# A bias of the expert layer, added on chip by VectorE and stored once, in place of a store and adding DMAs

## The diff under test

The store of `x_sb` and the four adding DMAs are gone, with ScalarE's eight copies. TensorE writes the eight pieces to banks 0 to 5, and the last two (6, 7) again to banks 4 and 5. VectorE adds each piece from PSUM to `x_sb` in place: four pieces between the low parts of the first expert's units 0 and 1, two behind the low parts of the first tokens, two behind unit 2. TensorE starts the first expert's hidden bias only when the first four have been added, and computes pieces 6 and 7 inside the first expert's products, behind those of unit 0. The sync queue stores the finished tiles: 0 and 1 behind the load of unit 6, 2 and 3 behind that of unit 7, each as soon as its two adds are done. ScalarE waits for the first two stores before the high part of unit 4, and for the last two before unit 5. VectorE no longer waits for adding DMAs before the second expert.

```diff
@@ mixers, sync queue
-            for t in range(NT):
-                sp.dma_start(out_tiles[:, t, :], x_sb[:, t, :]).then_inc(out_begun, 16)
@@ experts
-        bias_part = [y, hu, sg, hg]
+        def output_bank(j):
+            return banks[j if j < 6 else j - 2][:, :]
@@ sync queue
             for k in range(RAW, KD):
                 load(0, k, w1_rows(0, k), turn0=True)
+                for t in (2 * (k - RAW), 2 * (k - RAW) + 1):
+                    sp.wait_ge(b2_added, 2 * t + 2)
+                    sp.dma_start(out_tiles[:, t, :], x_sb[:, t, :]
+                                 ).then_inc(b2_loaded_then_stored if t < 2 else out_begun, 16)
@@ GpSimd
-            pool.wait_ge(out_begun, 16 * NT)
-            for t in range(NT):
-                pool.wait_ge(b2_copied, 2 * t + 2)
-                pool.dma_start(out_tiles[:, t, :], bias_part[t][:, :], accum_op=ALU.add).then_inc(primed, 16)
...
-            pool.wait_ge(primed, 16 * (NT + 1))
+            pool.wait_ge(b2_loaded_then_stored, 16 * 5)
+            pool.wait_ge(out_begun, 16 * 2)
@@ ScalarE
-            for j in range(6):
-                copy_output_bias(j)
             for half in range(2):
                 upper_half(xh, half, xT_ready, half + 1, xh_set)
-            for j in range(6, 2 * NT):
-                copy_output_bias(j)
-
-            act.wait_ge(out_begun, 16 * NT)
             for i in range(AHEAD, KD):
+                if i == KEPT:
+                    act.wait_ge(b2_loaded_then_stored, 16 * 5)
+                if i == KEPT + 1:
+                    act.wait_ge(out_begun, 16 * 2)
                 split_high(0, i, True)
@@ VectorE
+            def add_output_bias(j):
+                dve.wait_ge(b2_ready, j + 2)
+                part = x_sb[:, j // 2, 512 * (j % 2):512 * (j % 2) + 512]
+                dve.tensor_tensor(part, part, output_bank(j), ALU.add).then_inc(b2_added, 1)
...
-            for i in range(2):
-                split_low(0, i, True)
+            split_low(0, 0, True)
+            for j in range(4):
+                add_output_bias(j)
+            split_low(0, 1, True)
             for half in range(2):
                 lower_half(xl, xh, half, xh_set, half + 1, xl_set)
+            for j in (4, 5):
+                add_output_bias(j)
             dve.wait_ge(rows_stored, 16 * NT)
             for i in range(2, KD):
                 split_low(0, i, True)
+                if i == 2:
+                    for j in (6, 7):
+                        add_output_bias(j)
...
             for i in range(2):
                 split_low(1, i)
-            dve.wait_ge(primed, 16 * (NT + 1))
             for half in range(2):
                 lower_half(xl, xh, half, xh_set, half + 3, xl_set)
@@ TensorE
             def output_bias(j):
                 if j >= 6:
-                    pe.wait_ge(b2_copied, j - 5)
-                pe.matmul(banks[(j + 4) % 6][:, :], gates_T[:, (j // 2) * P:(j // 2 + 1) * P],
+                    pe.wait_ge(b2_added, j - 1)
+                pe.matmul(output_bank(j), gates_T[:, (j // 2) * P:(j // 2 + 1) * P],
                           b2_rows[:, 512 * (j % 2):512 * (j % 2) + 512], start=True, stop=True).then_inc(b2_ready, 1)
@@ TensorE, first_units
+                    if k == 0:
+                        output_bias(6)
+                        output_bias(7)
@@ TensorE, before products_h(0, True)
-            for j in range(6, 2 * NT):
-                output_bias(j)
-            pe.wait_ge(b2_copied, 6)
+            pe.wait_ge(b2_added, 4)
```

More of the change, by code:

```diff
@@ L140, in build @@
         bias_stored = sem("bias_stored")
-        b2_loaded = sem("b2_loaded")
+        b2_loaded_then_stored = sem("b2_loaded_then_stored")
         landed = [sem(f"landed{j}") for j in range(RAW)]
@@ L148, in build @@
                w_router, b_router, rows_sb, gain2, bias_mem, bias, table_mem, tables, tab, rk, r_ss, past_part, xn2_rows,
-               rows_stored, b_exp1, b_exp2, out_tiles, out_begun, bias_pieces, bias_stored, b2_loaded)
+               rows_stored, b_exp1, b_exp2, out_tiles, out_begun, bias_pieces, bias_stored, b2_loaded_then_stored)
         with ExitStack() as split:
@@ L166, in build @@
             experts(nc, sem, banks, ring, wh, wl, wh_set, wl_set, xg, onesb, ident, tab, rk, bias, eq, slot_iota, landed,
-                    xn2_rows, out_rows, w_exp1, w_exp2, tables, hot, pairs, slot_tab, slot_rows, bias_pieces, bias_stored, table_blank, out_begun, rows_stored, primed, x_sb_r, rows_sb_r, gain2, b2_loaded, out_tiles, weighted, gate, over_f, over_flag, counts)
+                    xn2_rows, out_rows, w_exp1, w_exp2, tables, hot, pairs, slot_tab, slot_rows, bias_pieces, bias_stored, table_blank, out_begun, rows_stored, primed, x_sb_r, rows_sb_r, gain2, b2_loaded_then_stored, out_tiles, weighted, gate, over_f, over_flag, counts, x_sb)
         beyond = nc.values_load(over_flag[0:1, 0:1], min_val=0, max_val=1)
@@ L177, in mixers @@
            w_router, b_router, rows_sb, gain2, bias_mem, bias, table_mem, tables, tab, rk, r_ss, past_part, xn2_rows,
-           rows_stored, b_exp1, b_exp2, out_tiles, out_begun, bias_pieces, bias_stored, b2_loaded):
+           rows_stored, b_exp1, b_exp2, out_tiles, out_begun, bias_pieces, bias_stored, b2_loaded_then_stored):
     N1, N2, QL, QN, VG, KI = col_of
@@ L429, in _ @@
             for part in range(3):
-                sp.dma_start(gain2[32 * part:32 * part + 32, :], b_exp2).then_inc(b2_loaded, 16)
-            for t in range(NT):
-                sp.dma_start(out_tiles[:, t, :], x_sb[:, t, :]).then_inc(out_begun, 16)
+                sp.dma_start(gain2[32 * part:32 * part + 32, :], b_exp2).then_inc(b2_loaded_then_stored, 16)
             sp.wait_ge(x_again, 16 * (NT + 1))
@@ L1197, in experts @@
 def experts(nc, sem, banks, ring, wh, wl, wh_set, wl_set, xg, onesb, ident, tab, rk, bias, eq, slot_iota, landed,
-            xn2_rows, out_rows, w_exp1, w_exp2, tables, hot, pairs, slot_tab, slot_rows, bias_pieces, bias_stored, table_blank, out_begun, rows_stored, primed, x_sb_r, rows_sb_r, gain2, b2_loaded, out_tiles, weighted, gate, over_f, over_flag, counts):
+            xn2_rows, out_rows, w_exp1, w_exp2, tables, hot, pairs, slot_tab, slot_rows, bias_pieces, bias_stored, table_blank, out_begun, rows_stored, primed, x_sb_r, rows_sb_r, gain2, b2_loaded_then_stored, out_tiles, weighted, gate, over_f, over_flag, counts, x_sb):
     with ExitStack() as ctx:
@@ L1268, in experts @@
         bias_landed = sem("bias_landed")
-        b2_ready, b2_copied = sem("gates_then_b2_ready"), sem("b2_copied")
+        b2_ready, b2_added = sem("gates_then_b2_ready"), sem("b2_added")
         b2_high_set, b2_low_set = sem("b2_high_set"), sem("b2_low_set")
@@ L1403, in gated_rows @@
                                    ).then_inc(y_set, 1)
[L1405 to L1411, removed]
+            act.wait_ge(b2_loaded_then_stored, 16 * 3)
             act.activation(b2_rows, gain2[0:96, :], ACT.Copy).then_inc(b2_high_set, 1)
```

## The computation

```python
x = x + merged @ w_out                       # the mixers' result
x = x + moe(rms_norm(x, norm2_g), w_router, b_router, w_exp1, b_exp1, w_exp2, b_exp2)

# in moe, for every block of rows of one expert e, gates g:
hb = xb @ w_exp1[e] + b_exp1[e]              # 1024 -> 2048
hg = jnp.minimum(hb[:, :D_EXPERT], SWIGLU_LIMIT)
hu = jnp.clip(hb[:, D_EXPERT:], -SWIGLU_LIMIT, SWIGLU_LIMIT)
act = (hu + 1.0) * (hg * jax.nn.sigmoid(SWIGLU_ALPHA * hg))
y = act @ w_exp2[e] + b_exp2[e]              # 1024 -> 1024
return y * g[:, None].astype(y.dtype)
```

## The kernel as it stood

| | us |
|---|---|
| median of 3 runs | 1558.76 |
| the three runs | 1558.76, 1564.27, 1557.83 |
| time of the profiled execution | 1560.15 |
| its span in the trace | 1558.2 |
| TensorE busy | 1504.3 (97%) |
| VectorE busy | 1295.5 (83%) |
| ScalarE busy | 999.8 (64%) |
| GpSimd busy | 247.5 (16%) |
| mean granted TensorE clock | 0.981 |
| DMA: HBM read, written | 451.82 MB, 23.51 MB |

### One profiled run, no edit

The page is one execution under the profiler, slowest core; times in us unless marked ns, Lnnn a source line. Parts: engine busy times, 40 slices in busy tenths (PEclk is TensorE's granted clock), DMA queues, the critical chain, the costliest instruction groups (busy, mean ns, idle before and its releaser), DMA issues.

```text
span 1558.2 us, 20021 instructions
## 1 busy us (share of the span) xinstructions
PE 1504.3 (97%) x6831; PEld 1199.5 (77%) x6832; DVE 1295.5 (83%) x1189; ACT 999.8 (64%) x886; POOL 247.5 (16%) x138
## 2 busy tenths in 40 slices
PE   7899988999789999999999999999999999999997
PEld 4478875488668888888888888888888888888886
DVE  2578045654789999999999999999999999999995
ACT  3524244422567777777777677777777777777774
POOL 0024441320350101110000011110001101010001
PEclk9999999999599999999999999999999999999999
DMA  7112221122899999999999999999999999999993
GB/s 269 55 54 88 88 108 54 52 87 84 283 330 370 383 376 368 367 371 367 374 376 380 388 378 376 370 368 366 373 366 382 380 382 378 366 370 364 380 362 133
DMA packets 99685, 458.44 MB, mean 294 GB/s; under 512 B 15692, under 2 KB 18400, under 8 KB 66794
## 3 DMA queue, kind: packets, MB, share of 16 engines
q1 hardware_dynamic: 89034, 439.13, 72.6%
q0 software_dynamic: 10624, 18.95, 5.1%
HBM read 451.82 MB, written 23.51 MB: 305 GB/s over the span
## 4 chain that ended last, share of the span: by engine, by line
PE 68%; DMA 3%; DVE 1%; issue 1%; ACT 0%; POOL 0%; POOLq 0%; ACTq 0%
PE bank L1652 22%; PE bank L1654 21%; PE bank L1653 21%; PE bank L1633 4%; DMA out_y<-hg 2%; DVE wl L1484 1%; PE bank L1640 1%; DMA out_y<-y,slot_tab 1%; DMA xg<-in_w_exp,slot_tab 0%; DVE rows_sb_r L1484 0%; DMA xg<-xn_rows,row_in 0%; ACT wh L1386 0%; POOL out_y L1258 0%; DVE hg L1498 0%; DVE xl L1490 0%
## 5 line engine op out<-in xcount | busy, mean ns | idle before, releaser
L1484 DVE TENSOR_TENSOR wl<-ring,wh 128x2048 fp32r<-128x2048 f32 x256 | 577.8, 2287 | 39.4 <-ACT wh L1386 39.1
L1386 ACT ACTIVATE wh<-ring 128x2048 fp32r<-128x2048 f32 x254 | 479.2, 1915 | 44.1 <-DMA ring<-in_w_exp 34.7
L1652 PE MATMUL bank<-wh,xh 128*128 128x512 f32 x760 | 300.6, 396 | 0.0
L1654 PE MATMUL bank<-wh,xl 128*128 128x512 f32 x760 | 297.2, 391 | 0.0
L1653 PE MATMUL bank<-wl,xh 128*128 128x512 f32 x760 | 296.5, 390 | 0.0
L1484 DVE TENSOR_TENSOR rows_sb_r<-ring,x_sb_r 128x2048 fp32r<-128x2048 f32 x128 | 287.3, 2285 | 0.1
L1386 ACT ACTIVATE x_sb_r<-ring 128x2048 fp32r<-128x2048 f32 x128 | 240.6, 1910 | 12.7 <-DMA ring<-in_w_exp 12.4
L1247 POOL DMA_INDIRECT xg<-xn_rows,slot_tab x29 | 56.9, 1962 | 745.1 <-PE bank L1633 745.1
L1652 PEld LDWEIGHTS bank<-wh,xh 128*128 128x128 f32 x760 | 143.1, 188 | 36.2 <-issue 7.2
L1654 PEld LDWEIGHTS bank<-wh,xl 128*128 128x128 f32 x760 | 143.1, 188 | 30.5
L1653 PEld LDWEIGHTS bank<-wl,xh 128*128 128x128 f32 x760 | 143.2, 188 | 29.1
(11 more groups left out here) (297 smaller groups left out, 2310.8 us busy)
## 6 DMA issues: line engine op xcount, KB each, us to landing
ring<-in_w_exp SPq DMA_DIRECT2D x384, 1024.0 KB, 8.9
ring<-in_w_in SPq DMA_DIRECT2D x6, 2048.0 KB, 8.3
x_sb<-in_x SPq DMA_DIRECT2D x8, 512.0 KB, 4.2
ring<-in_w_out SPq DMA_DIRECT2D x2, 2048.0 KB, 8.2
ring<-in_w_proj_a SPq DMA_DIRECT2D x1, 2048.0 KB, 7.4
ring<-in_w_proj_b SPq DMA_DIRECT2D x1, 2048.0 KB, 7.5
xn_rows<-rows_sb SPq DMA_DIRECT2D x4, 512.0 KB, 4.6
out_y<-x_sb SPq DMA_DIRECT2D x4, 512.0 KB, 13.0
```

The lines of the kernel that those rows point to most:

```text
L1386: act.activation(high(w), ring[:, q, :], ACT.Copy).then_inc(wh_set, 1)
L1484: dve.tensor_tensor(low(w), ring[:, q, :], high(w).bitcast(F32), ALU.subtract).then_inc(wl_set, 1)
L1652: pe.matmul(bank, a_high, high(w)[:, cols], start=start, stop=False)
L1654: return pe.matmul(bank, a_low, high(w)[:, cols], start=False, stop=stop)
```

## On the chip

Run time went up by 0.62%.

The changed kernel takes 1568.57 us (median of 9 runs, 1566.15 to 1571.16) against 1558.76 us (median of 9, 1556.45 to 1564.27). The ratio is 1.0062 with a 95% interval of 1.0053 to 1.0071: it is slower by 0.62%, 9.7 us. The profiled execution took 1568.08 us with a span of 1566.5 us, 8.3 us over that of before.

What follows compares the result with a forecast made beforehand. TensorE, busy without a gap from 455 us, was taken as the bound, so only its start there counts. 2.4 + 0.8 - 0.9 = +2.3 us on 1558.8 gave about 1561 us, 8 times in 10 between 1556.5 and 1567.

Steps and rivals of the forecast that it cites:

- the other four adds fall where VectorE runs ahead: VectorE's adds behind the first four, in the first expert: claimed to fall where VectorE runs ahead, with no term in the sum.
- the four adds ahead of the first products: VectorE before TensorE's first products: four adds from PSUM, 2.8 us less about 0.4 us of waiting, cost 2.4 us.
- two bias matmuls at half clock: TensorE, inside the first expert's products: two bias matmuls at half clock cost 0.4 us each, 0.8 us.
- the DMA wait: VectorE before the second expert's token parts: without the last adding DMA it starts near 442.9, not 443.81; 0.9 us gained.
- a sync queue held behind the last adds: Near 423 us: stores 2 and 3 and second expert's loads late, some 7 us more, 1568 us; no chance of its own.
- the shorter gap between the experts: TensorE before the second expert: if the shorter gap kept the clock up, some 2 us back; no chance of its own.

## Review

### Why the kernel became slower by 9.7 us, and where the prediction was wrong

The prediction was 1561 us with a range up to 1567; measured were 1568.57 us. It held no term for the main cause.

**The main cause: a gather on GpSimd's queue became late.** VectorE's eight adds of 0.6 us delay by 4.9 us the slots that GpSimd needs for its 16 table writes. Then the writes themselves take 8.5 us longer, as more of them meet VectorE's low parts. Behind all sixteen stands the gather of the third expert's tokens. It went out 16.7 us later (2.9 us of this are scatter from ahead of the expert block), and TensorE waited 3.70 us for it (2.44 in a second trace) and came back at half clock, 0.50, for some 2.7 us. With nothing changed but that gather issued behind eight of the writes, the time fell from 1568.57 to 1562.12 us. Each against the kernel before in its own set of runs, this is 1.0062 and 1.0016, so 7.2 us of the 9.7. With VectorE's adds put alone into the kernel before, that kernel became slower by 0.45%.

**The step that failed: "the other four adds fall where VectorE runs ahead".** The prediction put them at nothing. For TensorE's need of the low parts this was right: TensorE was full from 425 to 445 us. But what VectorE writes has a second consumer in this stretch. VectorE writes the slots of the table between its low parts, and GpSimd's instructions follow in the order of the program from there to a gather that TensorE needs at about 476 us. Even the first four adds were counted for one consumer only. The kernel before had its gather out at 453.40 us for a use at 472.85 us: 19.5 us, and 7.9 to 9.6 us of them go to the landing. Some 10 us of slack were more than the 4.9 us of adds; the 8.5 us that the sixteen writes grew by took the rest. Of these 8.5 us, 3.5 are in the first nine writes, where one write took 8.54 us, and 5.0 in the last seven, six of which now fell beside VectorE's next low parts (1.9 to 2.8 us each; in the kernel before five of the seven took 0.98).

**The stall among the table writes.** In the kernel before, a write that meets VectorE's run of four low parts (430.39 to 439.28 us) ends about 0.94 us behind the start of VectorE's next instruction: 431.25 and 2.28 make 433.53, and the second low part started at 432.59. In the changed kernel the write at 436.80 missed all such openings and ended at 445.34, 0.9 us behind the end of the whole run (435.56 and 8.89 make 444.45). Writes with no such instruction beside them take about 0.98 us. The Trainium skill, "SBUF — State Buffer", section "Who interferes with whom", says that a VectorE instruction with two SBUF inputs contends with a GpSimd instruction that reads SBUF. The Trainium skill, "SBUF — State Buffer", section "Summary: rules for kernel authors", says that the second of the two to issue is blocked until the first has finished. The low parts have two SBUF inputs, and the writes take their row numbers from `slot_of` in SBUF. This trace agrees, but for the length: here the wait went over four instructions. The stall of 8.52 to 8.54 us came in all five traces where the writes began 24.7 to 25.7 us behind TensorE's first matmul of the expert block, and in none of the three where they began 19.9 to 22.9 us behind it. Why some openings are taken and others missed no run here shows.

**The terms that were foreseen.** Predicted were 2.4 us for the four adds ahead of the first products, 0.8 us for two bias matmuls at half clock, and 0.9 us back from the DMA wait, +2.3 us in all. With the late gather taken away the kernel is 1.0016 times the one before, 2.5 us (1.1 to 3.9), so the total fits. The first product came 1.95 us later (14.89 against 12.94 us behind TensorE's first matmul of the expert block), the two bias matmuls took 0.68 us (423.97 to 424.65), and TensorE's gap between the experts shrank from 5.40 to 4.49 us, by the 0.9 us foreseen. These make 1.7 us, yet in the first pair of traces (one profiled execution of each kernel) the second expert started only 0.6 us later (45.64 against 45.00 us).

The difference is the clock. In the changed kernel it stayed at 0.50 for about 4.0 us behind the first product (the 1 us window from 424 us has 0.79), in the kernel before for about 5.9 us (the window from 421 us has 0.77). By an estimate from these, 1.9 us less at half clock give back 0.9 us. A second trace of the kernel before had 0.86 in the 5 us around its first products and reached its second expert 2.9 us sooner than the first trace did (42.15 against 45.00 us). Against that one the changed kernel's two traces are 3.3 and 3.5 us later, as the clock was at 0.50 around the first products in both. So the fit of the total is in part luck: it is an average over executions whose clock differed. Whether the gap of 2.8 us that the adds open there keeps the clock down is not shown; the kernel before with adds had 0.84 in that window in spite of a gap of 2.5 us.

**The two rivals that were named.** The prediction named 1568 us for a sync queue held behind the last adds, with late stores and loads. That this number came out is luck. ScalarE did wait for the stores (6.24 and 4.86 us), but with the four stores put back at the end of the mixers and the adds kept, the time stayed at 1567.65 us. It also named some 2 us back, if the shorter gap between the experts kept the clock up. It did not: behind the gap of 4.49 us the clock was at 0.50 from 452 to 455 us.

**What stays open.** From the second expert on the first pair of traces shows 4.8 us for the gather and the clock behind it, the ratios of the runs 7.2 us. The kernel before with adds ran in two groups 5 us apart, so the wait may differ from execution to execution, and the profiled ones may have been among the milder; that was not settled. With the adds cut to 8 of 512 columns the kernel took 1561.28 us, so 0.13% was left, 2 us. Its trace shows nothing of them beside the first trace of the kernel before (second expert at 44.42 against 45.00 us, and 1110.73 against 1110.57 us from there to the end); beside the second trace it is 2.3 us later at the second expert, with the clock again at 0.50 around the first products. A clock that is up there in some executions of the kernel before alone would fit, and is not shown. Nothing ties the 2.9 us ahead of the expert block to the change: in the second traces the order was the other way round (404.63 us for the kernel before, 402.35 for the changed one).

### What to carry to other kernels

Before work is put on an engine that seems to run ahead, follow every consumer of what it writes behind that point, above all those that pass through an in-order DMA queue: the slack is that of the last instruction in the queue which a busy engine needs. A gather that the bottleneck engine waits for does not belong behind sixteen small writes whose result is needed later. And a gap on TensorE can cost more than its length: behind the one of 3.70 us the clock was at half for some 2.7 us, behind one of 1.2 us it stayed at 1.00.

### What was not expected of the hardware

- One indirect DMA issue on GpSimd took 8.5 us beside four VectorE subtractions in a row with both inputs in SBUF (2.2 us each); alone it takes 0.98 us, and in other traces it slipped in between two of them (1.9 to 2.3 us).
- The last seven of the sixteen issues took 5.0 us more than before, as they had slid beside VectorE's next low parts: a late start made the rest of the queue slower too.
- Behind a gap of 3.70 us TensorE's granted clock fell to 0.50 (a mean of 0.75 over the 5 us from 480 us), behind one of 4.49 us too (0.50 from 452 to 455 us), and in the second trace of the changed kernel behind one of only 2.44 us (0.50 from 476 to 479 us). Behind a gap of 1.12 us at 1543 us, and behind one of 1.19 us in the kernel before with adds, the windows of 5 us stayed at 1.00.
